# Scan of chunks: triangular inverses from non-zero blocks, by 32x32 products, both directions in one bank

### Which function is being tuned?

```python
def update(s, w_t, k_t, v_t, kk_t, a_t):
    sa = jnp.einsum('ebhvk,ebhk->ebhv', s, kk_t)
    return s * w_t[..., None, :] - sa[..., :, None] * (kk_t * a_t)[..., None, :] + v_t[..., :, None] * k_t[..., None, :]
...
def step(s, inp):
    s = update(s, *inp[:5])
    return s, jnp.einsum('ebhvk,ebhk->ebhv', s, inp[5])

s, ys = lax.scan(step, s0, xs + (tm(r),))
```

### Which lines change?

The inverses are held as 32 columns of a block row instead of 64 (`XY`), and the products of the doubling take only the blocks that are not zero. From 16 to 32 a product has 32x32 weights, 16 moving columns, and lies on one of four diagonal 32x32 tiles of the array (`Q4`); from 32 to 64 it has 32 moving columns. The results of both directions lie in one PSUM bank at `w16`, in one each for `x16` and `y16`, and in one at `w32`. VectorE handles both directions in one pass; a column of zeros and ones for each partition (`EDGE`) takes the place of the 64x64 masks. The full inverse that the solves read is a new tile, `YF`: its diagonal 32x32 blocks are written by GpSimd (`yd_0`, `yd_1`), the others by VectorE from PSUM (`yf_0`, `yf_1`); a product with the identity brings zeros to the other half. `oo_1` goes ahead of `A_0`, and `oo_2` ahead of `A_1`. GpSimd clears `XY`, now half as large, after `y32` instead of `oo_2`.

```diff
--- before.py
+++ after.py
...
         PEM = Marks(pe_done, (
-            (0, "w16_0 w16_1 x16_0 y16_0"), (1, "l01 l11"), (0, "x16_1 y16_1"), (-1, "vr"),
-            (0, "w32_0 w32_1 y32_0 y32_1 oo_0"), (1, "A_0"), (0, "oo_1"), (1, "A_1"),
-            (0, "oo_2 mr_0 mr_1"), (1, "kT_0"), (0, "mr_2 n_0 cg yt"), (1, "kT_1"), (0, "n_1"), (1, "tV"),
+            (0, "w16"), (1, "l01 l11"), (0, "xy16"), (-1, "vr"),
...
-        PO = Marks(pool_done, ((1, "s00 s10 s01 s11 sub turn"),))
+        PO = Marks(pool_done, ((1, "s00 s10 s01 s11"), (0, "yd_0 yd_1"), (1, "sub turn")))
...
@@ -2162,7 +2157,12 @@
                     if n == 0:
                         yield
                 if n:
-                    pool.wait_ge(pe_done, PEM["oo_2", n - 1])
+                    pool.wait_ge(dve_done, DV["y16", n - 1])
+                    for e in range(2):
+                        PO.done(nc.gpsimd.tensor_scalar(YF[:, e, :, :, 32 * e:32 * e + 32], XY[:, 2 + e], EDGE[:, 2 + e:3 + e],
+                                                        None, ALU.mult), f"yd_{e}", n - 1)
+                    pool.wait_ge(pe_done, PEM["y32", n - 1])
+                    pool.wait_ge(pool_done, PO["yd_1", n - 1])
                     sub.link(nc.gpsimd.memset(XY[:, :, :, :, :].rearrange("p a h j t -> p (a h j t)"), 0.0))
                     pool.wait_ge(inv16_out, 32 * n)
                 sub.link(nc.gpsimd.memset(YB, 0.0))
...
-            def squares(b, lhs, rhs):
-
-                for j in range(6):
-                    for h in range(2):
-                        for p, pr in enumerate(H2):
-                            last = nc.tensor.matmul(PS[pr, b + h, 64 * j:64 * j + 64], lhs(pr, h, j), rhs(pr, h, j),
-                                                    start=True, stop=True)
-                return last
...
@@ -2304,7 +2313,7 @@
                 for k, (e, j) in enumerate(turns):
                     for h in range(2):
                         for q, qr in enumerate(H2):
-                            last = nc.tensor.matmul(PS[qr, b + h, 128 * k:128 * k + 128], XY[qr, 2 + e, h, j, :],
+                            last = nc.tensor.matmul(PS[qr, b + h, 128 * k:128 * k + 128], YF[qr, e, h, j, :],
                                                     beside(KINT[qr, e, h, j, :], BVT[qr, e, h, j, :]),
                                                     start=True, stop=True)
...
+            def first_level(i):
+                b = back("w16", i)
+                pe.wait_ge(xy_in, 128 * i + 128)
+                if i == 0:
+                    pe.wait_ge(sub_step, W16_CLEARED)
+                out = sixteen(b)
+                for e in range(2):
+                    for h, j in ALL_HJ:
+                        for g, r in enumerate(Q4):
+                            c = 32 * (g % 2)
+                            last = nc.tensor.matmul(out[r, e, h, j, :], AM[r, i % 2, e, h, j, c:c + 32],
+                                                    XY[r, e, h, j, EARLIER[e]], start=True, stop=True)
+                PEM.done(last, "w16", i)
+
+            def first_inverse(i):
+                b = back("xy16", i)
+                pe.wait_ge(dve_done, DV["w16", i])
+                for bank, left, right in ((b, lambda r, e, h, j: XY[r, 2 + e, h, j, :], lambda r, e, h, j: W16[r, e, h, j, EARLIER[e]]),
+                                          (b + 1, lambda r, e, h, j: W16[r, e, h, j, :], lambda r, e, h, j: XY[r, 2 + e, h, j, LATER[e]])):
+                    out = sixteen(bank)
+                    for e in range(2):
+                        for h, j in ALL_HJ:
+                            for r in Q4:
+                                last = nc.tensor.matmul(out[r, e, h, j, :], left(r, e, h, j), right(r, e, h, j),
+                                                        start=True, stop=True)
+                PEM.done(last, "xy16", i)
+
+            def second_level(i):
+                b = back("w32", i)
+                pe.wait_ge(dve_done, DV["x16", i])
+                out = thirty_two(b)
+                for h, j in ALL_HJ:
+                    for e in range(2):
+                        for p in range(2):
+                            early, late = Q4[2 * p + e], Q4[2 * p + 1 - e]
+                            c = 32 * (1 - e)
+                            last = nc.tensor.matmul(out[late, h, j, :], AM[early, i % 2, e, h, j, c:c + 32],
+                                                    XY[early, e, h, j, :], start=True, stop=True)
+                PEM.done(last, "w32", i)
+
+            def second_inverse(i):
+                b = back("y32", i)
+                pe.wait_ge(dve_done, DV["y16", i])
+                pe.wait_ge(dve_done, DV["w32", i])
+                for e in range(2):
+                    out = thirty_two(b + e)
+                    for h, j in ALL_HJ:
+                        for p in range(2):
+                            early, late = Q4[2 * p + e], Q4[2 * p + 1 - e]
+                            c = 32 * (1 - e)
+                            nc.tensor.matmul(out[early, h, j, :], W32[late, h, j, :], XY[late, 2 + e, h, j, :],
+                                             start=True, stop=True)
+                            last = nc.tensor.matmul(out[late, h, j, :], IDENT2[late, c:c + 32], XY[late, 2 + e, h, j, :],
+                                                    start=True, stop=True)
+                PEM.done(last, "y32", i)
...
+                    second_level(i)
+                    second_inverse(i)
+                    pe.wait_ge(pool_done, PO["yd_1", i])
+                    pe.wait_ge(dve_done, DV["yf_0", i])
                     pe.wait_ge(act_done, AC["bv_1", i])
                     solve(i, "oo_0", [(0, j) for j in range(4)])
+                    pe.wait_ge(dve_done, DV["yf_1", i])
+                    solve(i, "oo_1", [(1, j) for j in range(4)])
                 if here(n):
                     pe.wait_ge(dve_done, DV["bt_0", n])
                     pe.wait_ge(act_done, AC["first_0", n])
                     gram(n, 0)
                 if here(i):
-                    pe.wait_ge(dve_done, DV["y32_1", i])
-                    solve(i, "oo_1", [(1, j) for j in range(4)])
+                    solve(i, "oo_2", [(e, j) for e in range(2) for j in (4, 5)])
                 if here(n):
                     pe.wait_ge(dve_done, DV["bt_1", n])
                     pe.wait_ge(act_done, AC["first_1", n])
@@ -2439,7 +2488,6 @@
                     if n == 0:
                         yield
                 if here(i):
-                    solve(i, "oo_2", [(e, j) for e in range(2) for j in (4, 5)])
                     transition(i, 0)
                     transition(i, 1)
                 if here(n):
...
-            def masked(b, mask):
-                return mask.unsqueeze(1).broadcast_to([128, 2, 6, TC])
-
-            def level(i, l, e):
-                name = ("w16", "w32")[l] + f"_{e}"
-                v.wait_ge(pe_done, PEM[name, i])
-                b = back_bank(name)
-                DV.done(nc.vector.tensor_tensor(WI[:, e], banked(b), masked(b, LV[:, l, e:e + 1, :]), ALU.mult), name, i)
-
-            def lessen(i, name, dst):
-                v.wait_ge(pe_done, PEM[name, i])
-                DV.done(nc.vector.tensor_tensor(dst, dst, banked(back_bank(name)), ALU.subtract), name, i)
+            def first_level(i):
+                v.wait_ge(pe_done, PEM["w16", i])
+                v.wait_ge(scan_in, 16 * 4)
+                DV.done(nc.vector.tensor_tensor(strided(W16[:, 0, 0, 0, 0:1], (T // 2 + 16, 2), (32, 12), (1, 16)),
+                                                PS[:, back_bank("w16"), 0:HALF].rearrange("p (e k t) -> p e k t", e=2, k=12),
+                                                strided(EDGE[:, 0:1], (1, 2), (0, 12), (0, 16)), ALU.mult), "w16", i)
+
+            def lessen(i, name, dst, bank):
+                DV.done(nc.vector.tensor_tensor(dst, dst, PS[:, bank, 0:HALF].rearrange("p (e k t) -> p e k t", e=2, k=12),
+                                                ALU.subtract), name, i)
+
+            def first_inverse(i):
+                v.wait_ge(pe_done, PEM["xy16", i])
+                b = back_bank("xy16")
+                lessen(i, "x16", strided(XY[:, 0, 0, 0, 0:1], (T // 2 + 16, 2), (32, 12), (1, 16)), b)
+                lessen(i, "y16", strided(XY[:, 2, 0, 0, 16:17], (T // 2 - 16, 2), (32, 12), (1, 16)), b + 1)
+
+            def second_level(i):
+                v.wait_ge(pe_done, PEM["w32", i])
+                DV.done(nc.vector.tensor_scalar(W32[:, :, :, :], thirty_two(back_bank("w32")), -1.0, None, ALU.mult), "w32", i)
+
+            def second_inverse(i, e):
+                v.wait_ge(pe_done, PEM["y32", i])
+                c = 32 * (1 - e)
+                DV.done(nc.vector.tensor_copy(YF[:, e, :, :, c:c + 32], thirty_two(back_bank("y32") + e)), f"yf_{e}", i)
 
...
             for i, n, c in ROUNDS:
                 if here(i):
-                    level(i, 0, 0)
```

(73 more changed lines are left out.)

### What does the profiler show before the change?

How to read it: one execution, slowest core, us unless ns; L and a number is a source line. 1 busy time by engine, 2 the same in 40 slices (tenths; PEclk the granted TensorE clock), 3 DMA queues, 4 the chain that set the end, 5 groups by cost and what they waited for, 6 DMA issues and landing times. The chain is left out here.

```text
span 2495.4 us, 50322 instructions
## 1 busy us (share of the span) xinstructions
PE 2289.3 (92%) x22240; PEld 1919.4 (77%) x22240; DVE 947.5 (38%) x1499; ACT 655.8 (26%) x1019; POOL 863.6 (35%) x699
## 2 busy tenths in 40 slices
PE   5999989979699999999969998999999987999997
PEld 3778855655399999999828987888888765888785
DVE  3112265980410000122397125676777524000123
ACT  4111066421410000122232133444444223011112
POOL 2222300100133434434215453333333243666562
PEclk9999999989799999999979999999999988999998
DMA  6555530001012121111212342222222121222221
GB/s 255 207 210 187 211 111 18 1 34 42 26 60 67 59 65 61 59 67 60 53 59 67 108 158 56 43 42 43 43 43 41 23 96 66 92 92 93 92 94 66
DMA packets 139265, 204.05 MB, mean 82 GB/s; under 512 B 87783, under 2 KB 97511, under 8 KB 131912
## 3 DMA queue, kind: packets, MB, share of 16 engines
q1 hardware_dynamic: 139080, 201.26, 25.0%
HBM read 183.93 MB, written 17.30 MB: 81 GB/s over the span
## 5 line engine op out<-in xcount | busy, mean ns | idle before, releaser
L258 POOL CAST TMP_r<-WR 128x1024 fp32r<-128x1024 f32 x120 | 126.8, 1056 | 728.2 <-DMA WR<-in_ffn_w_dram 438.4
L277 PE MATMUL PS<-H_r,TMP_r 128*128 128x384 f32 (+1 forms) x1088 | 330.2, 359 | 10.9 <-DVE Y_r L494 10.9
L277 PE MATMUL PS<-Y_r,TMP_r 128*128 128x384 f32 (+1 forms) x1088 | 330.0, 358 | 3.7 <-DVE H_r L494 3.7
L260 POOL TENSOR_TENSOR WR_r<-WR,TMP_r 128x1024 fp32r<-128x1024 f32 x120 | 289.5, 2412 | 9.6
L417 DVE TENSOR_TENSOR P<-TMP,PS 128x768 f32 (+1 forms) x44 | 36.1, 821 | 562.9 <-PE PS L277 562.9
L277 PEld LDWEIGHTS PS<-H_r,TMP_r 128*128 128x128 f32 x1088 | 202.2, 190 | 27.4 <-DVE Y_r L494 11.6
L277 PEld LDWEIGHTS PS<-Y_r,TMP_r 128*128 128x128 f32 x1088 | 201.5, 190 | 19.3 <-DVE H_r L494 4.0
L277 PE MATMUL PS<-H_r,WR_r 128*128 128x384 f32 x736 | 191.4, 341 | 0.0
L400 ACT ACTIVATE TMP<-PS 128x768 f32<-128x768 f32 (+1 forms) x44 | 31.0, 706 | 526.5 <-PE PS L277 526.5
L594 PE MATMUL PS<-H_r,TMP_r 128*128 128x384 f32 x704 | 150.8, 336 | 3.2 <-DVE H_r L632 2.2
L277 PE MATMUL PS<-Y_r,WR_r 128*128 128x512 f32 x352 | 139.4, 396 | 0.0
(11 more groups left out here) (320 smaller groups left out, 4538.3 us busy)
## 6 DMA issues: line engine op xcount, KB each, us to landing
WR<-in_ffn_w_dram SPq DMA_DIRECT2D x88, 512.0 KB, 3.5
TMP<-in_mod_w_dram SPq DMA_DIRECT2D x40, 1024.0 KB, 4.9
WR<-in_down_dram SPq DMA_DIRECT2D x44, 512.0 KB, 3.5
WR<-in_mix_w_in_dram SPq DMA_DIRECT2D x24, 512.0 KB, 7.0
WR<-in_rw_w_rkv_dram SPq DMA_DIRECT2D x24, 512.0 KB, 4.2
P<-in_mod_w_dram SPq DMA_DIRECT2D x4, 2048.0 KB, 21.7
vkr_dram<-extra SPq DMA_DIRECT2D x16, 384.0 KB, 4.8
scan_front<-vkr_dram SPq DMA_DIRECT2D x16, 384.0 KB, 4.0
```

Source lines behind the costliest of these rows:

```text
L258: nc.gpsimd.tensor_copy(hi, raw).then_inc(weights_hi, 1)
L260: nc.gpsimd.tensor_tensor(lo, raw, hi.bitcast(F32), ALU.subtract).then_inc(weights_split, 1)
L277: last = nc.tensor.matmul(PS[:, bank + b, 0:h1 - h0], w, x[:, h0:h1], start=k + p == 0, stop=k == CT - 1 and p == 2)
```

### What were the times without the change?

| | |
|---|---|
| median of 3 runs | 2502.8 us (2498.32 to 2507.42) |
| profiled execution | 2497.23 us, span 2495.4 us |
| TensorE matmul busy | 2289.3 us, 92% of the span, 22240 records |
| TensorE weight load busy | 1919.4 us, 77% |
| VectorE busy | 947.5 us, 38% |
| ScalarE busy | 655.8 us, 26% |
| GpSimd busy | 863.6 us, 35% |
| mean granted TensorE clock | 0.96 |

### What was predicted before the run?

The scan was taken as bound by nearly gapless TensorE, with an equally long loop through GpSimd's substitution. First solve at 11.5 instead of 16.9 us, about 4 of 5.4 us kept, 32 us over eight rounds: 2502.8 becomes 2472, range 2452 to 2497.

### Faster or slower?

The kernel now needs 3.8% more time.

The changed kernel took 2599.07 us, the median of four runs, beside 2503.79 us for the kernel before: a ratio of 1.0383, 95% interval 1.0353 to 1.0413. It is 95 us slower, where 32 us less was forecast.

A forecast was written before the change was run, and what follows sets the result against it.

The forecast's parts named there:

- 32 us less was forecast: Whole kernel: about 4 us of 5.4 kept in each of the scan's eight rounds, 2502.8 becoming 2472 us.
- A record of a small product takes about 8 ns, so 864 take 6.9 us: Block products on TensorE in each scan round: 864 records at 8 ns, 6.9 us, instead of 15.0 us.
- The row it was taken from, the gram product: TensorE's 48 records on four 64x64 tiles, 15.6 ns each; smaller weights and fewer moving columns should about halve that.
- 11.5: First solve in a scan round starts after about 11.5 us instead of 16.9.
- Six VectorE passes of 0.55 us, three or four of them bare: VectorE emptying results each round: six passes of 384 elements replace ten of 768; bare hops cost about 2.5 us.
- GpSimd's masks under 0.5 us apiece: Two new GpSimd masks of 384 elements cost under 0.5 us each and end before the solve needs them.
- The later second gram product costs 1.5 us a round: Loop through GpSimd's substitution: second gram product now also waits behind the third solve, 1.5 us.
- The strongest way to slower: Small-product records no faster than 15.6 ns, 13.5 us; bare hops and later gram product outweigh 1.5 us saved; 2512 us; slower 0.09.

### Why was the prediction wrong?

The main cause is that TensorE ran out of instructions. The change put 864 matmul records, each with its weight load, in place of 480 per round, in bursts that consume them faster than they are brought. In the kernel after, TensorE stood for 68.4 us of the scan in gaps that no other engine explains, against 3.7 us before. The 31 gaps over 1 us lie a multiple of 256 instructions apart, within one, whatever line they fall in: 128 records with their weight loads are 256 instructions. A gap with the 128 records that follow it took 3.5 to 4.8 us. Two runs show that this is the cause. The old kernel with each block product cut in two by its weight columns, and nothing else of the change, took 2586.24 us against 2499.48, with 66.5 us of such gaps at its block products, and at full clock in the stretch read. The changed kernel with half of the doubling's products (each moved the columns of two heads over the first head's weights, so that the columns stayed as many, and all waits stayed) took 2508.77 us.

The Trainium skill's page "Runtime: NRT & Kernel Launch", section "Instruction fetch mechanics", says that an engine's instructions are refilled in blocks of 16 KiB, which are 256 instructions, and that crossing a block is mostly hidden. The trace agrees with the block: the gaps are a multiple of 256 instructions apart, and 6144 matmuls and loads more came in 24 packets more (24 x 256 = 6144) of 16.4 KB each (2.54 MB in 155). With "mostly hidden" it disagrees in the runs of small products: in one round that was read, 1.7 to 2.1 us stood open at five crossings of six; the one without a gap came behind a block that held the longer low-rank products.

That the refill is what is late can be seen in the trace, which also holds the start and the length of each packet of the instruction queue. In the kernel after, each of the 31 gaps over 1 us in the scan ended 1.20 to 1.54 us after such a packet had come in; in the old kernel with its products cut in two, each of 41 ended 1.22 to 1.60 us after one. By chance this would be so for about one gap in fourteen, the share of the scan's time that lies so far behind a packet. One turn in full: a gap ends at 1769.35, the next packet starts at 1770.47 and is in at 1771.71, and the next gap ends at 1773.09. So a turn of 3.74 us was 1.12 us until the packet started, 1.24 us of transfer and 1.38 us until the next record, while the 128 records themselves took 1.90.

Point by point:

- A record of a small product takes about 8 ns, so 864 take 6.9 us. The rate was right in the first burst of a round, at full clock: 164 records in 1.56 us with the last one's 0.2 us, 8.3 ns each. The later bursts, at a granted clock of 0.50, took 13.3 ns. The total was the step that failed: the rate of a short burst was carried over to 864 records in a row. The row it was taken from, the gram product, is 48 records long, too short to show the limit. In the round read the 864 records took 21.8 us: 12.5 us busy (16.56 us less 2.93 of low-rank products and 1.11 of transposes) and 9.3 us in five gaps for instructions. From the first block product to the first solve it was 27.3 us, not 11.5.
- Six VectorE passes of 0.55 us, three or four of them bare. A pass took 0.56 us. In the round read two stood bare: TensorE waited 0.74 us between `w32` and `y32` and 0.69 us ahead of the solve, 1.4 us where 2.5 had been put. The size of a pass held, the waits came out smaller, and neither weighs much.
- GpSimd's masks under 0.5 us apiece. They took 1.2 us each, and still ended 6.9 us before the solve: wrong in size, right in effect.
- The later second gram product costs 1.5 us a round. With the order of the solves changed alone the old kernel took 2504.33 us against 2499.48, 0.6 us a round.
- The strongest way to slower was named as an issue rate no better than 15.6 ns, ending at 2512 us. Its own terms, 2.5 us of bare hops and 1.5 us of the later gram product against 1.5 us saved, add up to 20 us over eight rounds, so 2523 us. Issue was the right place, but as a gap after 128 records, not as a rate of each, and so its size was missed.
- The clock was in no term. The stretch of small products with its gaps had a granted clock of 0.55: it was at 1.00 in the first burst and, from the gap behind it on, at 0.50, the lower of the two levels, 1.2 GHz. What ran among and behind the small products paid for it: the same 104 records of low-rank products took 29.8 us instead of 20.3, and the solves 63.1 instead of 46.2, 26 us in all. The changed kernel with half the doubling's products keeps this loss (25 us) though most of its gaps are gone. So the 32 us forecast had a second loss of nearly that size against it. Whether they would have come in with instructions enough, or at the higher clock, was not tried.

The account of the kernel after: TensorE idle 86.9 us more, of which some 65 us are gaps for instructions (68.4 less 3.7) and 10 us bare waits for VectorE (6.0 between `w32` and `y32`, 4.2 ahead of the solve), and busy 10.0 us more. In these 10.0 us, 26 us of lowered clock outweigh 16 us saved elsewhere; the 16 is the remainder and was not measured by itself.

### What carries over to other kernels?

Count instructions as a resource of TensorE. An f32 product leaves two matmuls and two weight loads here, and over a stretch of several hundred records about 23 to 29 ns a record was all that was to be had (22.6 in the old kernel with its products cut, 3.74 us for 128 between two gaps of the new one), however small the product. Cutting the zeros out of a block product saves columns but not instructions: before splitting, compare records times that figure with the time that the large products take (here 480 at 31 ns, just at the limit), and prefer fewer products with more columns.

### What did the runs show of the hardware that was not expected?

- TensorE took 32x32 products at 8.3 ns a record, or 13.3 ns at the lowered clock, and 64x32 products at about 14 ns, for some 124 to 192 records, and then stopped, mostly for 1.4 to 2.3 us, in the rounds read. The kernel before shows the same once, on a small scale: 0.9 us of issue gap at the state products, which ended 1.26 us after an instruction packet had come in.
- The granted clock fell to 0.55 in a stretch in which TensorE was busy for 16.56 of 27.20 us with products of 16 and 32 columns on 32x32 tiles. In the old kernel with its products cut to 64x32, busy for 17.61 of 27.60 us, it stayed at 1.00. What makes the difference is not shown.
